# Two weight chunks of a decoder layer loaded as transfers of 112, 8, 4, 2, 1 and 1 partitions

## The chip, the cores and the metric

The kernel runs on the 8 cores of one Trainium2 chip. Each core has TensorE (PE, matmuls), VectorE (DVE), ScalarE (ACT), GpSimd (POOL) and SyncE (SP, which here only issues transfers), and 16 DMA engines that bring data from the chip's memory into its on-chip memory of 128 partitions. The metric is the device time of the slowest core in microseconds (us).

## The reference

One layer of a decoder with 256 tokens of width 1024, all in float32: one input projection, eight heads of causal attention beside a gated linear recurrence with a short convolution, an output projection, a layer norm, an MLP with a squared ReLU, and a second layer norm.

```
proj = x @ w_in                       # 1024 x 2560: q, k, v, recurrence, gate
attn = attention(q, k, v)             # 8 heads, causal, linear position bias
lru  = rg_lru(conv(xr)) * gelu(gr)
x    = layer_norm(alpha * x + concat(attn, lru) @ w_out)   # 1024 x 1024
h    = square(relu(x @ w_up + b_up))                       # 1024 x 4096
x    = layer_norm(alpha * x + h @ w_down + b_down)         # 4096 x 1024
```

## The kernel before

Each core computes 32 of the 256 tokens from the output projection on. All weights go to every core, in 46 chunks of 128 partitions x 2048 float32 (8192 bytes in a partition, 1 MB in a chunk): 0 to 9 are the input projection, 10 to 13 the output projection, 14 to 29 the MLP's first matrix (`w_up`), 30 to 45 its second (`w_dn`). The on-chip ring has 17 slots, and chunk n goes to slot n % 17.

SP issues everything in the order of the chunks. From chunk 17 on it first waits until PE has used the chunk that had the slot before (`used(n - RING)`). Each chunk is one transfer over 128 partitions, issued at L191, with a semaphore of its slot; `arrived(n)` gives the semaphore and the value that PE waits for, 16 for each time that the slot was filled. The last chunk is the exception: it is four transfers over all 128 partitions, cut by columns (L189). Between the first chunks three small transfers pass: `rows` (4 partitions), `par` (128 x 36) and `gates` (128 x 512).

PE takes the chunks in the same order. `up(u, k)` (L387) multiplies chunk 14 + 8u + k by the normalised rows: four matmuls of 512 columns, which the trace has as eight records. `down(f)` (L410) uses half a chunk, so chunk 30 + f // 2: four matmuls of 256 columns, eight records. From f = 24 to 28 four transposes with no use for the result (`keep_busy`, L419) follow each `down`. The last half chunk is used in three pieces. After the last `down` comes the second layer norm (L661, L625 to L640, L503, L506, L369 to L373) and the output's transfer (L195).

Of the kernel before, what the change touches and what calls it, by code (L numbers as in the profile page):

```python
# [35 lines left out]
KT = D // P  # L36
# [4 lines left out]
CHUNK = 2048  # L41
RING = 17
BLK = 64
WARM_FROM, WARM_TO, WARM = 24, FF // P - 3, 4
ALPHA = 2.0 ** 0.25
SCALE = DH ** -0.5
# [4 lines left out]
XR0, K0, Q0, V0, GR0, OUT0, UP0, DN0 = 0, 2, 4, 6, 8, 10, 14, 30  # L51
# [11 lines left out]
def hybrid_layer(nc, xt_d, w_in_d, w_out_d, w_up_d, w_dn_d, gate_d, par_d, rows_d, out_d):  # L63
    with ExitStack() as ctx:
# [3 lines left out]
        def sem(name):  # L68
            return ctx.enter_context(nc.semaphore(name))
# [45 lines left out]


        slot_in = [sem(f"slot_in{n}") for n in range(RING)]
        last_in = [sem(f"last_in{n}") for n in range(1 + len(LAST))]
        xt_in = sem("xt_in")
        par_in, rows_in, gate_in, out_done = sem("par_in"), sem("rows_in"), sem("gate_in"), sem("out_done")  # L120
# [23 lines left out]
        def slot(n):  # L144
            return ring[:, n % RING, :]

        def arrived(n):

            return slot_in[n % RING], 16 * (n // RING + 1)

        def used(n):

            if n < K0:
                return xr_ok, 2 * (n - XR0 + 1)
            if n < Q0:
                return k_ok, 2 * (n - K0 + 1)
            if n < V0:
                return q_ok, 1
            if n < GR0:
                return v_ok, 2  # L160
            if n < OUT0:
                return gr_ok, 1
            if n < UP0:
                return mix_used, n - OUT0 + 1
            if n < DN0:
                return up_used, n - UP0 + 1
            return down_used, n - DN0 + 1
# [4 lines left out]
        @block.sync  # L172
        def _(sy):

            sy.dma_start(xt[:, :, :], xt_d).then_inc(xt_in, 16)
            sy.dma_start(slot(0), w_in_d[0]).then_inc(slot_in[0], 16)
            sy.dma_start(rows, rows_d).then_inc(rows_in, 16)
            sy.dma_start(par[:, :], par_d).then_inc(par_in, 16)
            for n in range(1, N_CHUNKS):
                src = (w_in_d[n] if n < OUT0 else w_out_d[n - OUT0] if n < UP0 else w_up_d[n - UP0] if n < DN0  # L180
                       else w_dn_d[n - DN0])
                if n == RING - 2:
                    sy.wait_ge(spread_ok, N_ROWS // 512)
                if n >= RING:
                    sy.wait_ge(*used(n - RING))
                if n == N_CHUNKS - 1:

                    for h, c in enumerate([slice(0, D)] + [slice(D + G * a, D + G * b) for a, b in LAST]):
                        sy.dma_start(slot(n)[:, c], src[:, c]).then_inc(last_in[h], 16)  # L189
                else:  # L190
                    sy.dma_start(slot(n), src).then_inc(slot_in[n % RING], 16)  # L191
                if n == 1:
                    sy.dma_start(gate_c, gate_d).then_inc(gate_in, 16)
            sy.wait_ge(ln_ok, 2)
            sy.dma_start(out_d, y[:, :]).then_inc(out_done, 16)  # L195
            sy.wait_ge(out_done, 16)
# [3 lines left out]
        def _(pool):  # L200
# [23 lines left out]
            for h in range(2):  # L224
                r = slice(h * BLK, (h + 1) * BLK)
                if h == 1:
# [11 lines left out]
        def _(pe):  # L238
# [13 lines left out]
            for j in range(JT):  # L252
                pe.wait_ge(*arrived(XR0 + j // 2))
                if j == 2:
                    pe.wait_ge(spread_w_ok, 3)
                    pe.wait_ge(rows_in, 16)
                    spread_rows(0)
                if j >= 2:
                    pe.wait_ge(xr_out, j - 1)
                channels(XR0 + j // 2, j, bank[j % 2][:, 0:SEQ], xr_ok)  # L260

            def keys(j):
                pe.wait_ge(*arrived(K0 + j // 2))
                if j >= 2:
                    pe.wait_ge(k_out, j - 1)
                channels(K0 + j // 2, j, bank[2 + j % 2][:, 0:SEQ], k_ok)
# [20 lines left out]
            def own_rows(chunk, dst, done):  # L287

                for k in range(KT):
                    if k % 4 == 0:  # L290
                        pe.wait_ge(*arrived(chunk + k // 4))
                    w = slot(chunk + k // 4).rearrange("p (k c) -> p k c", k=4)
                    for g in range(G):
                        i = pe.matmul(dst[g * OWN:(g + 1) * OWN, 0:P], xt[:, k, FIRST_OWN:],  # L294
                                      w[:, k % 4, g * P:(g + 1) * P], start=k == 0, stop=k == KT - 1)
                i.then_inc(done, 1)
# [5 lines left out]
            for k in range(KT):  # L302
                g, b = divmod(k, 2)
# [77 lines left out]

            def up(u, k):

                pe.wait_ge(*arrived(UP0 + u * KT + k))
                w = slot(UP0 + u * KT + k).rearrange("p (g c) -> p g c", g=G)
                for g in range(G):
                    i = pe.matmul(bank[4 + u][g * OWN:(g + 1) * OWN, :], x1_t[:, k % 2, (k // 2) * OWN:(k // 2 + 1) * OWN],  # L387
                                  w[:, g, :], start=k == 0, stop=k == KT - 1)
                i.then_inc(up_used, 1)
# [7 lines left out]
            def down(f):  # L397

                n, last = DN0 + f // 2, f == FF // P - 1
                if n == N_CHUNKS - 1:  # L400
                    pe.wait_ge(last_in[f % 2], 16)
                elif f % 2 == 0:
                    pe.wait_ge(*arrived(n))
                w = slot(n)[:, (f % 2) * D:(f % 2 + 1) * D]
                u, g0, b = f // 16, f // 4 % 4, f % 4
                for m, (a, c) in enumerate(LAST if last else [(0, QW)]):
                    if m > 0:
                        pe.wait_ge(last_in[1 + m], 16)
                    for g in range(G):
                        i = pe.matmul(bank[1][g * OWN:(g + 1) * OWN, a:c], h_t[:, u, b, g0 * OWN:(g0 + 1) * OWN],  # L410
                                      w[:, G * a + g * (c - a):G * a + (g + 1) * (c - a)], start=f == 0,
                                      stop=last and c == QW)
                if f % 2 == 1:
                    i.then_inc(down_used, 1)
# [7 lines left out]
            for k in range(KT):  # L422
                up(0, k)
            for k in range(KT):
                up(1, k)
                if k == 2:
                    turn_h(0)
            pe.wait_ge(ht_out, 1)
            for f in range(FF // P):
                if f == 4:  # L430
                    turn_h(1)
                if f == 16:
                    pe.wait_ge(ht_out, 2)
                down(f)
                if WARM_FROM <= f < WARM_TO:
                    keep_busy(WARM)
# [239 lines left out]
def _layouts(inp):  # L676
# [11 lines left out]
        "gates": np.ascontiguousarray(np.stack([np.asarray(inp["w_rg"])[0], np.asarray(inp["w_ig"])[0]])  # L688
                                      .reshape(2, JT, P, BLK).transpose(2, 0, 1, 3)),
        "par": np.ascontiguousarray(np.concatenate(  # L690
# [41 lines left out]
```

## Time and profile before

| | us |
|---|---|
| three runs: median (lowest to highest) | 162.62 (162.16 to 162.89) |
| the profiled execution | 162.31 |
| its span on core 6, the slowest | 160.6 |
| spans of the eight cores | 157.9 to 160.6 |
| busy on core 6: PE, DVE, ACT, POOL | 122.3, 31.7, 30.2, 5.6 |
| PE's waits for `w_dn` transfers at L410 | 14.1 |
| read from the chip's memory on core 6 | 49.60 MB, 310 GB/s over the span |

The profile is of one execution. Times in it run from the start of the span of the core that is shown. PE is granted a clock between 0.50 and 1.00 of full speed; the DMA share is the mean over a core's 16 DMA engines, so that a share of 0.0625 is one engine at work.

### The profile page before, as it was taken

Reading aid. Unit: us, or ns where it says so; the run is one execution under the profiler, and the core shown is the slowest. Engines: PE = TensorE matmul, PEld = TensorE weight load, DVE = VectorE, ACT = ScalarE, POOL = GpSimd, SP = SyncE. Lnnn points to the kernel's source line nnn. Section 1 sums busy time; section 2 is a strip of 40 time slices with the busy share of each in tenths; the row PEclk is TensorE's granted clock in tenths of the full one; section 3 lists DMA queues with packets and bytes.
Section 4 is the critical chain, followed back from the end, with each engine's and each line's share of the span. In section 5 each row is a group of like instructions: output and inputs, shape, how many; then the busy total and the mean of one; then the engine's idle time right before and its main releaser. Section 6 shows DMA issues by size and latency. Waiting matters only on the chain.

```text
span 160.6 us, 2066 instructions; the slowest of 8 cores (157.9 to 160.6 us)
## 1 busy us (share of the span) xinstructions
PE 122.3 (76%) x890; PEld 65.1 (41%) x890; DVE 31.7 (20%) x87; ACT 30.2 (19%) x58; POOL 5.6 (3%) x21
## 2 busy tenths in 40 slices
PE   0029999999999899999669995456745856759971
PEld 0017868568888643456312220012211212214441
DVE  0007029940020466403320300021000000000013
ACT  3000020320499734344110010000100000000010
POOL 7000600000000000000000000000000000000000
PEclk9999999977999999999978987557555555555685
DMA  4999999999999999999999999999999999999500
GB/s 122 239 315 312 345 339 318 353 351 341 347 355 347 331 341 347 331 353 347 326 361 337 312 314 306 345 363 331 324 361 339 351 359 341 337 355 293 195 6 33
DMA packets 7649, 49.87 MB, mean 311 GB/s; under 512 B 980, under 2 KB 1364, under 8 KB 1748
## 3 DMA queue, kind: packets, MB, share of 16 engines
q1 hardware_dynamic: 7640, 49.74, 91.8%
q8 instruction: 7, 0.11, 0.4%
q14 instruction: 2, 0.02, 0.1%
HBM read 49.60 MB, written 0.13 MB: 310 GB/s over the span
## 4 chain that ended last, share of the span: by engine, by line
PE 49%; DMA 43%; SPq 3%; DVE 1%; ACT 1%; issue 1%; DVEq 0%
PE bank L248 21%; DMA ring<-w_dn_dram 20%; DMA ring<-w_up_dram 17%; PE bank L314 9%; DMA ring<-w_in_dram 6%; PE bank L410 4%; PE bank L241 3%; SPq L191 3%; PE bank L419 3%; PE bank L294 2%; PE bank L361 2%; PE bank L281 2%; PE bank L387 1%; PE bank L348 1%; PE bank L328 1%
## 5 line engine op out<-in xcount | busy, mean ns | idle before, releaser
L248 PE MATMUL bank<-xt,ring 128*128 128x256 f32 x128 | 33.3, 425 | 11.2 <-DMA ring<-w_in_dram 11.2
L410 PE MATMUL bank<-ring,decay 128*32 128x256 f32 (+2 forms) x272 | 28.9, 565 | 14.1 <-DMA ring<-w_dn_dram 14.1
L248 PEld LDWEIGHTS bank<-xt,ring 128*128 128x128 f32 x128 | 27.4, 216 | 17.2 <-issue 11.2
L387 PE MATMUL bank<-ring,root 128*32 128x512 f32 x128 | 19.4, 751 | 5.6 <-DMA ring<-w_up_dram 5.1
L410 PEld LDWEIGHTS bank<-ring,decay 128*32 128x32 f32 x272 | 9.3, 147 | 32.6 <-DMA ring<-w_dn_dram 21.7
L314 PE MATMUL bank<-ring,xt 128*128 128x512 f32 x32 | 14.2, 596 | 0.0
L387 PEld LDWEIGHTS bank<-ring,root 128*32 128x32 f32 x128 | 3.9, 124 | 18.7 <-DMA ring<-w_up_dram 9.8
L503 ACT ACTIVATE root<-kt,neg_local 128x256 f32<-128x256 f32 x2 | 1.0, 507 | 46.7 <-DVE neg_local L625 46.7
L661 DVE SCALAR_TENSOR_TENSOR kt<-root,bank 128x256 f32<-128x256 f32 x1 | 0.4, 422 | 46.5 <-PE bank L410 46.5
L314 PEld LDWEIGHTS bank<-ring,xt 128*128 128x128 f32 x32 | 5.9, 191 | 7.1 <-issue 7.1
L515 ACT COPY decay<-bank 128x512 f32<-128x512 f32 x2 | 1.2, 586 | 30.7 <-PE bank L394 30.7
L655 DVE TENSOR_TENSOR gate_r<-bank,spread 128x512 f32<-128x512 f32 x2 | 1.4, 692 | 24.3 <-PE bank L387 24.3
L563 DVE SCALAR_TENSOR_TENSOR xc<-xrp,par,xc 128x256 f32<-128x256 f32 x12 | 5.8, 485 | 0.4
L241 PE MATMUL bank<-ring,spread_w 4*128 4x512 f32 x10 | 4.8, 608 | 0.0
L419 PE MATMUL bank<-ident 128*128 128x128 f32 x20 | 4.7, 375 | 0.0
L419 PEld LDWEIGHTS bank<-ident 128*128 128x128 f32 x20 | 3.0, 188 | 3.4 <-issue 3.4
L454 ACT COPY xrp<-bank 128x256 f32<-128x256 f32 x4 | 1.5, 372 | 14.3 <-PE bank L248 14.3
L294 PE MATMUL bank<-ring,xt 128*32 128x128 f32 x128 | 3.9, 274 | 0.0
L579 DVE TENSOR_TENSOR gate_i<-gate_i,xc 128x1024 f32<-128x1024 f32 x1 | 1.2, 1224 | 13.4 <-ACT gate_i L469 13.4
L294 PEld LDWEIGHTS bank<-ring,xt 128*32 128x32 f32 x128 | 3.4, 110 | 1.1 <-issue 1.1
L361 PE MATMUL bank<-ring,cat 128*32 128x256 f32 x64 | 3.7, 380 | 0.0
L281 PE MATMUL bank<-xc,gate_w 128*128 128x256 f32 x16 | 3.6, 379 | 0.0
(113 smaller groups left out, 79.0 us busy)
## 6 DMA issues: line engine op xcount, KB each, us to landing
ring<-w_up_dram SPq DMA_DIRECT2D x16, 1024.0 KB, 26.0
ring<-w_dn_dram SPq DMA_DIRECT2D x15, 1024.0 KB, 32.8
ring<-w_in_dram SPq DMA_DIRECT2D x10, 1024.0 KB, 21.6
ring<-w_out_dram SPq DMA_DIRECT2D x4, 1024.0 KB, 34.2
xt<-xt_dram SPq DMA_DIRECT2D x1, 1024.0 KB, 6.6
ring<-w_dn_dram SPq DMA_DIRECT2D x1, 512.0 KB, 32.3
prob<-gates_dram SPq DMA_DIRECT2D x1, 256.0 KB, 12.6
ring<-w_dn_dram SPq DMA_DIRECT2D x1, 256.0 KB, 30.9
```

The costliest lines, as they stand in the source:

```text
L191: sy.dma_start(slot(n), src).then_inc(slot_in[n % RING], 16)
L241: pe.matmul(bank[2 + n][:, :], spread_w[:, :], rows[:, 512 * n:512 * (n + 1)], start=True, stop=True).then_inc(spread_ok, 1)
L248: i = pe.matmul(dst, w[:, j % 2, k, :], xt[:, k, :], start=k == 0, stop=k == KT - 1)
L281: i = pe.matmul(bank[(0, 1, 6, 7)[j]][:, n * SEQ:(n + 1) * SEQ], gate_w[:, n, j, :], xc[:, j * SEQ:(j + 1) * SEQ], start=True, stop=True)
L294: i = pe.matmul(dst[g * OWN:(g + 1) * OWN, 0:P], xt[:, k, FIRST_OWN:], w[:, k % 4, g * P:(g + 1) * P], start=k == 0, stop=k == KT - 1)
L314: i = pe.matmul(bank[4 + s][:, :], xt[:, k, s * P:(s + 1) * P], w[:, k % 4, :], start=k == 0, stop=k == KT - 1)
L328: i = pe.matmul(bank[2 + n][g * OWN:(g + 1) * OWN, 0:SEQ], qt[:, h, :], kt[:, h // 2, :], start=True, stop=True)
L361: i = pe.matmul(bank[3][g * OWN:(g + 1) * OWN, 0:QW], cat[:, k, :], w[:, n % 2, g * QW:(g + 1) * QW], start=n == 0, stop=n == KT - 1)
L387: i = pe.matmul(bank[4 + u][g * OWN:(g + 1) * OWN, :], x1_t[:, k % 2, (k // 2) * OWN:(k // 2 + 1) * OWN], w[:, g, :], start=k == 0, stop=k ...
L410: i = pe.matmul(bank[1][g * OWN:(g + 1) * OWN, a:c], h_t[:, u, b, g0 * OWN:(g0 + 1) * OWN], w[:, G * a + g * (c - a):G * a + (g + 1) * (c ...
L419: pe.transpose(bank[7][:, 0:P], ident[:, :], ident[:, :])
L563: V.scalar_tensor_tensor(dst, xrp[:, j, t:t + SEQ], par[:, c:c + 1], bias_t[:, j, :] if t == 0 else dst, ALU.mult, ALU.add).then_inc(conv_ ...
```

## The change

Chunks 22 and 40 are each loaded by six transfers over disjoint partitions, 112, 8, 4, 2, 1 and 1 of them, each with a semaphore of its own. PE waits for all six before it uses the chunk (`wait_arrived`). For the other chunks of the same slots (39, in the slot of 22) the awaited value is one filling lower. The data, the order of the chunks and all computation stay.

```diff
+CUT, SHARES = (22, 40), (0, 112, 120, 124, 126, 127, 128)
...
+        share_in = {n: [sem(f"share_in{n}_{a}") for a in SHARES[:-1]] for n in CUT}
...
+        def wait_arrived(engine, n):
+
+            if n in CUT:
+                for s in share_in[n]:
+                    engine.wait_ge(s, 16)
+            else:
+                before = sum(m % RING == n % RING and m < n for m in CUT)
+                engine.wait_ge(slot_in[n % RING], 16 * (n // RING + 1 - before))
...
+                elif n in CUT:
+
+                    for s, a, b in zip(share_in[n], SHARES, SHARES[1:]):
+                        sy.dma_start(slot(n)[a:b], src[a:b]).then_inc(s, 16)
                 else:
                     sy.dma_start(slot(n), src).then_inc(slot_in[n % RING], 16)
...
-                pe.wait_ge(*arrived(UP0 + u * KT + k))
+                wait_arrived(pe, UP0 + u * KT + k)
...
-                    pe.wait_ge(*arrived(n))
+                    wait_arrived(pe, n)
```

SP's queue around chunk 22 (the one that waits for `q_ok` second). The names are those of the semaphores that SP waits for. Before:

```order
L191 DMA ring<-w_up_dram 128x2048 [waits k_ok] x2
L191 DMA ring<-w_up_dram 128x2048 [waits q_ok] x2
L191 DMA ring<-w_up_dram 128x2048 [waits v_ok] x2
L191 DMA ring<-w_up_dram 128x2048 [waits gr_ok] x2
L191 DMA ring<-w_up_dram 128x2048 [waits mix_used] x3
```

and in the changed kernel:

```order
L206 DMA ring<-w_up_dram 128x2048 [waits k_ok] x2
L206 DMA ring<-w_up_dram 128x2048 [waits q_ok]
L204 DMA ring<-w_up_dram 112x2048 [waits q_ok]
L204 DMA ring<-w_up_dram 8x2048
L204 DMA ring<-w_up_dram 4x2048
L204 DMA ring<-w_up_dram 2x2048
L204 DMA ring<-w_up_dram 1x2048 x2
L206 DMA ring<-w_up_dram 128x2048 [waits v_ok] x2
```

Five transfers have come in between the large part of chunk 22 and SP's wait for `v_ok`. Chunk 40 is cut in the same way among the fifteen whole chunks of `w_dn`: nine of those that wait for `up_used`, its six parts, and four more.

PE's queue around chunk 40, where it is used (`slot_in5` is chunk 39's semaphore, `slot_in7` chunk 41's). Before:

```order
L410 MATMUL bank<-ring,decay 32x256 [waits slot_in5]
L410 MATMUL bank<-ring,decay 32x256 x7
L410 MATMUL bank<-ring,decay 32x256 [waits slot_in6]
L410 MATMUL bank<-ring,decay 32x256 x7
L410 MATMUL bank<-ring,decay 32x256 [waits slot_in7]
```

and in the changed kernel:

```order
L425 MATMUL bank<-ring,decay 32x256 [waits slot_in5]
L425 MATMUL bank<-ring,decay 32x256 x7
L425 MATMUL bank<-ring,decay 32x256 [waits share_in40_124,share_in40_126,share_in40_120,share_in40_127,share_in40_112,share_in40_0]
L425 MATMUL bank<-ring,decay 32x256 x7
L425 MATMUL bank<-ring,decay 32x256 [waits slot_in7]
```

The matmuls and their order are the same; one wait has become six. At chunk 22 (L387, now L402) it is the same.

## Rows read from the trace of the kernel before

**Rows 1.** Spans and mean granted clock of cores

```profile
core 0: 159.2 us, clock 0.820
core 1: 158.2 us, clock 0.793
...
core 4: 157.9 us, clock 0.807
...
core 6: 160.6 us, clock 0.799
```

**Rows 2.** The page's 40 slices of core 6: PE busy, PE clock, DMA

```profile
PE   0029999999999899999669995456745856759971
...
PEclk9999999977999999999978987557555555555685
DMA  4999999999999999999999999999999999999500
```

**Rows 3.** Chain that ended last, core 6: start us, us, what

```profile
78.16 27.27 DMA ring<-w_up_dram
...
111.97 32.76 DMA ring<-w_dn_dram
...
144.78 1.08 PE bank L410 x8
...
153.53 1.76 PE bank L410 x40
155.29 0.03 issue
```

**Rows 4.** Stretches, core 6: PE, PEld, DVE, ACT, POOL busy, PEclk, DMA share, GB/s

```profile
9.00:12.00 3.00, 0.81 (x2) 0.75 (x3) 0.00 (x0) 0.00 (x0) 0.00 (x0) 1.00 0.93 287
12.00:15.00 3.00, 3.00 (x8) 2.38 (x8) 2.03 (x13) 0.20 (x1) 0.00 (x0) 1.00 0.98 307
...
60.00:76.00 16.00, 15.75 (x171) 8.43 (x173) 5.70 (x15) 6.69 (x11) 0.00 (x0) 1.00 1.00 344
...
120.00:135.00 15.00, 9.67 (x80) 3.06 (x80) 0.00 (x0) 0.00 (x0) 0.00 (x0) 0.50 0.99 343
```

**Rows 5.** The same view, core 6, end of the stream

```profile
150.00:150.50 0.50, 0.50 (x3) 0.50 (x4) 0.00 (x0) 0.00 (x0) 0.00 (x0) 0.56 0.77 279
150.50:151.00 0.50, 0.50 (x7) 0.23 (x9) 0.00 (x0) 0.00 (x0) 0.00 (x0) 0.81 0.41 150
151.00:151.50 0.50, 0.50 (x9) 0.07 (x2) 0.00 (x0) 0.00 (x0) 0.00 (x0) 0.81 0.17 66
151.50:152.00 0.50, 0.50 (x5) 0.41 (x4) 0.00 (x0) 0.00 (x0) 0.00 (x0) 0.81 0.13 53
152.00:152.50 0.50, 0.50 (x10) 0.17 (x8) 0.00 (x0) 0.00 (x0) 0.00 (x0) 0.81 0.25 78
152.50:153.00 0.50, 0.50 (x10) 0.22 (x3) 0.00 (x0) 0.00 (x0) 0.00 (x0) 0.81 0.10 35
153.00:153.50 0.50, 0.50 (x8) 0.29 (x9) 0.00 (x0) 0.00 (x0) 0.00 (x0) 0.81 0.05 18
```

**Rows 6.** The same view, core 1, end of the stream

```profile
150.00:150.50 0.50, 0.50 (x10) 0.18 (x2) 0.00 (x0) 0.00 (x0) 0.00 (x0) 0.81 0.62 207
150.50:151.00 0.50, 0.50 (x5) 0.29 (x4) 0.00 (x0) 0.00 (x0) 0.00 (x0) 0.81 0.23 80
151.00:151.50 0.50, 0.50 (x9) 0.30 (x12) 0.00 (x0) 0.00 (x0) 0.00 (x0) 0.81 0.04 12
```

**Rows 7.** Chain that ended last, core 0

```profile
152.16 1.76 PE bank L410 x40
153.92 0.03 issue
```

**Rows 8.** SP: issues at 54.2 and 54.6 us, their landing, SP's longest slot wait

```profile
L191 SPq DMA_DIRECT2D ring<-w_up_dram x2: 328/382/436, 54.2 to 54.6; - x2
...
DMA to landing us min/median/max: 24.2/25.5/26.8
...
SPq L191 <- PE bank L314: 15.5, 1, 15.5
```

**Rows 9.** SP: issues of chunks 39 and 40, their landing

```profile
L191 SPq DMA_DIRECT2D ring<-w_dn_dram x2: 2102/2277/2452, 104.4 to 106.6; - x2
...
DMA to landing us min/median/max: 31.5/31.8/32.2
```

**Rows 10.** PE, instructions in order of time, core 6: start, us, idle before

```profile
82.22 11.67 PE L387 MATMUL bank<-ring,root 128*32 128x512 f32 x88 [0.46 <-ACT root L512]
...
138.78 1.94 PE L410 MATMUL bank<-ring,decay 128*32 128x256 f32 x16 [0.89 <-DMA ring<-w_dn_dram]
142.25 1.94 PE L410 MATMUL bank<-ring,decay 128*32 128x256 f32 x16 [1.54 <-DMA ring<-w_dn_dram]
```

## The prediction

> **What bounds the kernel now.** I read the spans first: eight cores of 157.9 to 160.6 us, core 6 the last [rows 1]. The profiled execution took 162.31 us, 1.71 us more than its span and 0.31 us under the median of 162.62; all sums below are made against 162.31. Next the slices of the page [rows 2]: the 16 DMA engines stand at nine tenths or more from the second slice to the last but three, while TensorE (PE) has room from the middle on. The chain [rows 3] says the same: from 78.16 us to 144.74 it is almost all weight transfers. The reader is to see that the kernel is a stream of 46 chunks of 1 MB and that its end is set by when the last chunks are in SBUF.
>
> Two things about the end of the stream matter. First its pace: in 60 to 76 and 120 to 135 us the engines' share is 1.00 and 0.99 and they move 344 and 343 GB/s [rows 4]. So a chunk takes 1.0486 MB / 344 GB/s = 3.05 us, and one row of 8192 bytes (one partition of a chunk) takes one engine 8192 B x 16 / 344 GB/s = 0.38 us; with 128 partitions over 16 engines that is eight rows for each. Second, its end is ragged. On core 6 the share falls to 0.41 in 150.5 to 151.0, and then runs on at 0.17, 0.13, 0.25, 0.10 and 0.05 to about 153.5 [rows 5]: one or two engines of 16 are still at work after the rest have finished. Summing share x 16 x 0.5 us from 150.0 on gives 0.77 + 0.41 + 0.17 + 0.13 + 0.25 + 0.10 + 0.05 = 1.88, so 15.0 engine-us. The last engine has 3.45 of them; the other fifteen share 11.6, so they end at 150.8 on average. The last engine is 2.65 us behind the mean of the others. On core 1 the same sum from 150.0 (0.62, 0.23, 0.04) is 7.1 engine-us with an end near 151.3: its last engine is 0.9 us behind the others' 150.4 [rows 6]. That is the difference between the slowest and a fast core, and it is what a change of shares can act on.
>
> What follows the last byte: on core 6 PE works without a pause from 144.78 to 155.29 us and starts its last piece (x40) at 153.53, with the last row landing at about the same time [rows 3, 5]. On core 0 the last piece starts at 152.16 and ends at 153.92 [rows 7]. [...]
>
> **The change part by part.**
>
> *The shares.* Chunks 22 and 40 go as 112 + 8 + 4 + 2 + 1 + 1 partitions. 112 is seven rows on each of 16 engines. The small ones I take to put one row on as many engines as they have partitions, always beginning with the same engine. Per cut chunk: engine 0 has 7 + 1 + 1 + 1 + 1 + 1 = 12 rows, engine 1 has 10, engines 2 and 3 have 9, engines 4 to 7 have 8 as before, engines 8 to 15 have 7. At 0.38 us a row that is +1.53, +0.76, +0.38, 0 and -0.38 us, and over both chunks +3.05, +1.53, +0.76, 0 and -0.76 us. The bytes are the same, so the mean end of all sixteen stays. No row names an engine; that the shares lie so is taken from the change as told.
>
> [...]
>
> *What the relief is worth.* If the late engine is among those with seven rows, it ends 0.76 us earlier, at 153.45 - 0.76 = 152.7. It is not worth more than that: two rows of the 368 that it moves are all it is spared. Bounds 0 to -0.76 us.
>
> *What the load is worth.* Engine 0 is, as far as rows show, one of the pack. It would end at 150.8 + 3.05 = 153.85 on core 6, 0.4 us after today's last; if it makes up half of the first cut's 1.53 us in the 70 us that remain, at 153.1, which is 0.35 us before it. An engine alone can go faster than 0.38 a row: in 151.5 to 152.0 two engines (0.13 x 16) moved 53 GB/s, so 0.32 us a row [rows 5]; whether it does so while all are busy no row shows. On core 1 engine 0 would end at 150.4 + 3.05 = 153.5, 2.2 us later than today's last, which lifts that core from 158.2 to about 160.4, still under core 6's 160.6. So the load does not move the slowest core much, but it brings all eight cores to the same height, and the slowest of eight equals takes the worst scatter.
>
> *SP's issues.* Ten more transfers. Chunk 22 is issued at 54.6 us in 0.44 us and lands 26.8 us later; SP then stands until 70.5 for its next slot [rows 8]. Five more issues of 0.33 to 0.44 us are about 2 us inside that pause: nothing. Chunk 40 is issued at 106.6, where an issue takes 2.45 us, and lands 32.2 us later [rows 9]. There an issue waits until the queue has room. If each of the five small ones took as long, chunk 41 would be issued 12.3 us later, from a lead of 32: nothing again. Without that lead it would be 12 us in full.
>
> *PE's waits.* The first matmul of each cut chunk waits for six semaphores in place of one. For chunk 22 this is free: PE runs through 88 matmul records from 82.22 without a wait, chunk 22's behind those of eight earlier chunks [rows 10]. Chunk 40 is used the moment it lands, 138.78, after 0.89 us of idling; five waits more cost at most some tenths, and the next chunk comes at 142.25, 1.5 us after PE is through [rows 10]. If chunk 40 is itself late by an overloaded engine, up to that 1.5 us stays in the same cover.
>
> *Small transfers in line.* Does a small transfer cost the queue more than its bytes? The nearest rows are 9 to 15 us, where three small ones pass (40, 18 and 256 KB): 287 and 307 GB/s against 344 [rows 4]. The missing bytes are 3 x 57 + 3 x 37 = 282 KB, 0.82 us, 0.27 us for each. Ten would cost 2.7 us at most. But these have packets of 144 and 2048 bytes, and the last chunk's pieces show no such loss, so I take zero, and keep 2.7 for the range. [...]
>
> *Sum.* -0.76 (relief) against +0.4 to -0.35 (load, on core 6), and some +0.3 for eight cores that now end together: 162.31 + 0.0 + 0.3, or about 0.1 us over the median of 162.62. I take 162.7.
>
> **The rivals.**
>
> *A, the forecast:* relief and load cancel, 162.7.
>
> *B, the relief holds:* the late engine has seven rows on the slow cores and engine 0 catches up. 162.62 - 0.76 = 161.9, a little less where the scatter helps. For it: a lag of 2.65 us on core 6 leaves room for part of engine 0's load. Against it: core 1's lag of 0.9 leaves none.
>
> *C, the other side, engine 0 becomes the last:* its place is the end of the stream on every core. It decides once 3.05 us plus engine 0's own stand passes the 2.65 us lag of the present last one. With all of the load kept (+0.4) and one engine of eight cores a further 1 us behind its pack (the kind of lag that rows 6 show in a good core), the last row lands 1.4 us later: 162.62 + 1.4 = 164.0. For it: 3.05 us is more than the gap already without scatter. Against: chunk 22 is 70 us before the end, time to catch up in.
>
> *D, the shares are not what is said:* single rows are spread over many engines, or another rule assigns them. Then nothing changes: 162.6.
>
> *E, each small transfer costs:* ten at half the bound, 1.35 us: 164.0, up to 165.3. [...]
>
> **How the numbers follow.** A 0.43, B 0.20, C 0.27, D 0.05, E 0.05. A measurement of this kernel can tell about 0.5%, 0.81 us, from no change. B reaches that bound in a little over half of its cases, 0.12; C and E lie beyond it, with a few cases of A: 0.35; the rest is 0.53. The range: down to B with the scatter of the runs before (162.16 to 162.89), 161.6; up to C with the same, 164.3. Beyond it lie E's worse half and some of C.
>
> **What would show it.** After the change the windows of the last 4 us tell most: relief right, if the last shares end before 152.7 on core 6; C right, if one engine (share 0.06) works on alone past 153.8, on the fast cores too. The spans of the cores should lie closer together than 157.9 to 160.6. The median time from issue to landing of the small transfers tells about E, with the GB/s around 79 to 84 and 136 to 140 us below 340. I would be wrong in A if an engine makes up its lag within a few chunks (then B), or if the engines' order on a core is by chance from run to run (then neither relief nor load has a fixed receiver).

## The result and the profile after

| | before | changed |
|---|---|---|
| median of the runs (lowest to highest), us | 162.69 (162.16 to 162.89) | 168.88 (167.72 to 170.83) |
| the profiled execution, us | 162.31 | 167.72 |
| spans of the eight cores, us | 157.9 to 160.6 | 162.4 to 165.9 |

The ratio is 1.037, with a 95% interval of 1.032 to 1.043: 6.2 us slower by the medians and 6.0 by the ratio, beyond the range that was given (161.6 to 164.3). The ratios in this text leave out executions in a slower state, in which the cores of one die show a lower granted clock and take longer; here that is the 170.83, with medians of 163.7 us at 0.802 over cores 0 to 3 and of 165.8 us at 0.787 over cores 4 to 7. In a later series the same kernel had 168.06 against 162.27, ratio 1.031 (1.024 to 1.038).

The spans of the profiled execution, as in [rows 1], show that no core escaped:

```profile
core 0: 162.5 us, clock 0.792
core 1: 164.6 us, clock 0.795
...
core 4: 165.9 us, clock 0.782
...
core 6: 162.4 us, clock 0.800
```

The page's slices of the changed kernel (core 4) show where. The first row is the share in which the DMA engines are busy, the second what they move in each slice of 4.15 us:

```profile
DMA  4999999999999999999999999999999999999400
GB/s 124 267 301 304 332 360 314 362 342 338 344 366 330 344 340 354 332 352 271 198 379 366 312 326 344 334 360 336 346 348 340 348 251 235 288 388 266 153 4 32
```

The reader is to see that the share never falls, but that the rate does, twice: 271 and 198 GB/s around 76 to 84 us, 251, 235 and 288 around 133 to 145. Those are the times at which chunks 22 and 40 are on their way. A view by stretches of the same core shows it more closely; columns as in [rows 4]:

```profile
76.00:84.00 8.00, 5.23 (x44) 2.09 (x37) 2.53 (x10) 1.23 (x4) 0.00 (x0) 0.76 1.00 222
84.00:88.00 4.00, 4.00 (x28) 1.01 (x24) 0.00 (x0) 0.00 (x0) 0.00 (x0) 0.63 1.01 414
133.00:141.00 8.00, 3.87 (x32) 1.29 (x32) 0.00 (x0) 0.00 (x0) 0.00 (x0) 0.50 1.01 241
```

and core 6 of the kernel before in the first and third of these stretches:

```profile
76.00:84.00 8.00, 5.23 (x60) 2.46 (x56) 2.53 (x10) 1.23 (x4) 0.00 (x0) 0.88 0.99 344
...
133.00:141.00 8.00, 5.80 (x48) 1.84 (x48) 0.00 (x0) 0.00 (x0) 0.00 (x0) 0.50 0.99 337
```

A share of 1.00 with 222 GB/s means that all 16 engines are at work and a row of 8192 bytes takes, on average over these 8 us, 8192 x 16 / 222 = 0.59 us in place of 0.38. This is a slowing of all engines, not one engine with too many rows. Over the eight cores the means of the last column are 341 and 342 GB/s before, 239 and 235 after. At each cut 8 us x 102 to 107 GB/s, about 0.84 MB, are missing: 2.4 us of the stream. Some comes back at once: in 84 to 88 us the rate is 414.

The chain and PE show how it reaches the end. PE in order of time, columns as in [rows 10], from chunk 39 on:

```profile
138.45 1.93 PE L425 MATMUL bank<-ring,decay 128*32 128x256 f32 x16 [2.59 <-DMA ring<-w_dn_dram]
145.56 1.94 PE L425 MATMUL bank<-ring,decay 128*32 128x256 f32 x16 [5.17 <-DMA ring<-w_dn_dram]
147.69 1.93 PE L425 MATMUL bank<-ring,decay 128*32 128x256 f32 x16 [0.20 <-DMA ring<-w_dn_dram]
150.25 1.08 PE L425 MATMUL bank<-ring,decay 128*32 128x256 f32 x8 [0.62 <-DMA ring<-w_dn_dram]
```

Chunk 40 is used at 145.56 (138.78 before, [rows 10]) after 5.17 us of waiting, chunk 42 at 150.25 (144.78 before, [rows 3]). The end of the stream, the counterpart of [rows 5]:

```profile
154.00:156.00 2.00, 2.00 (x15) 0.71 (x13) 0.00 (x0) 0.00 (x0) 0.00 (x0) 0.63 0.45 171
156.00:158.00 2.00, 2.00 (x21) 0.80 (x20) 0.00 (x0) 0.00 (x0) 0.00 (x0) 0.81 0.16 54
158.00:159.00 1.00, 1.00 (x15) 0.65 (x15) 0.00 (x0) 0.00 (x0) 0.00 (x0) 0.81 0.02 8
```

From 154 us on that is (0.45 x 2 + 0.16 x 2 + 0.02) x 16 = 19.8 engine-us. The last engine has 4.3 of them (to 158.3), so the other fifteen end at 155.0 on average. Before it was 150.8 for the fifteen and 153.45 for the last. So of the slowest core's 4.9 us at the last row, 4.2 are common to all engines and 0.7 is a wider gap of the last one. The prediction had weighed only that gap.

The trace also has the moment at which each engine completes its part of each transfer, 16 completions for a whole chunk. From these records one can work out when the mean engine is through with a chunk. Over the eight cores it is 2.6 us later than before at chunk 23, 1.3 at chunk 38, 4.5 at chunk 41 and 3.75 at the last piece; the last engine is 5.1 us later there. So about half of the first loss is made up again before the second cut, and a quarter of the second before the end.

### The profile page after: what moved, and what is told of

It reads as the page before. It is cut to its first block, busy times and chain, and to the rows that moved or that the text cites. A ratio compares the mean times of both kernels' runs of the same rounds, so it can differ in the third digit from the quotient of the medians.

```text
span 165.9 us, 2082 instructions; the slowest of 8 cores (162.4 to 165.9 us)
## 1 busy us (share of the span) xinstructions
PE 123.3 (74%) x890; PEld 64.7 (39%) x890; DVE 31.6 (19%) x87; ACT 30.2 (18%) x58; POOL 5.6 (3%) x21
## 4 chain that ended last, share of the span: by engine, by line
PE 46%; DMA 44%; SPq 5%; DVE 1%; issue 1%; ACT 1%; DVEq 0%
DMA ring<-w_dn_dram 20%; PE bank L263 19%; DMA ring<-w_up_dram 18%; PE bank L329 8%; DMA ring<-w_in_dram 6%; SPq L204 4%; PE bank L425 4%; PE bank L256 3%; PE bank L434 2%; PE bank L309 2%; PE bank L296 2%; PE bank L376 2%; PE bank L402 1%; PE bank L363 1%; PE bank L343 1%
## 5 line engine op out<-in xcount | busy, mean ns | idle before, releaser
L425 PE MATMUL bank<-ring,decay 128*32 128x256 f32 (+2 forms) x272 | 29.7, 577 | 18.2 <-DMA ring<-w_dn_dram 18.1
L263 PE MATMUL bank<-xt,ring 128*128 128x256 f32 x128 | 32.2, 415 | 11.3 <-DMA ring<-w_in_dram 11.3
L263 PEld LDWEIGHTS bank<-xt,ring 128*128 128x128 f32 x128 | 26.6, 210 | 17.0 <-issue 11.3
L402 PE MATMUL bank<-ring,root 128*32 128x512 f32 x128 | 20.5, 782 | 5.6 <-DMA ring<-w_up_dram 5.1
L402 PEld LDWEIGHTS bank<-ring,root 128*32 128x32 f32 x128 | 4.0, 129 | 19.9 <-DMA ring<-w_up_dram 10.3
## 6 DMA issues: line engine op xcount, KB each, us to landing
ring<-w_dn_dram SPq DMA_DIRECT2D x1, 896.0 KB, 34.9
```

The costliest lines, as they stand in the source:

```text
L263: i = pe.matmul(dst, w[:, j % 2, k, :], xt[:, k, :], start=k == 0, stop=k == KT - 1)
```

## The experiments

Three theories. **P, places:** what costs is which partitions a transfer covers: the rows of one over fewer than all 128 are slow on every engine. **L, load:** engine 0's twelve rows. **S** is the prediction's case E, a price of each small transfer.

All three are suppositions until a run bears on them. Engine 0 is the prediction's name for the engine that has a row of every small transfer. Ahead of the runs the author's estimates for P were 165.5 to 167 us for 112 and 16, 165 to 167 for the two halves, 164.5 to 166.5 for the middle 64 and 170 to 177 for eight times 16. They rest on a guess at how the places cost, and no run shows it.

In the summary "rate" is the mean over eight cores of the GB/s in 76 to 84 and in 133 to 141 us, from the same view as above. The ratios are against runs of the kernel before on the same chip.

| how chunks 22 and 40 are loaded | ratio (95% interval) | rate, GB/s |
|---|---|---|
| whole (before) | 1 | 341, 342 |
| 112, 8, 4, 2, 1, 1 (the change) | 1.037 (1.032 to 1.043) | 239, 235 |
| the change again | 1.031 (1.024 to 1.038) | 251, 254 |
| 112, 16 | 1.031 (1.024 to 1.038) | 234, 231 |
| 112, 16 again | 1.022 (1.016 to 1.029) | 267, 241 |
| 64, 64 | 1.033 (1.024 to 1.042) | 220, 228 |
| 64, 64 again | 1.039 (1.034 to 1.045) | 220, 214 |
| middle 64, 32, 32 | 1.018 (1.010 to 1.025) | 274, 278 |
| middle 64, 32, 32 again | 1.013 (1.006 to 1.019) | 269, 267 |
| eight times 16 | 1.035 (1.028 to 1.042) | 203, 226 |
| two halves by columns | 1.007 (1.004 to 1.010) | 322, 339 |
| six pieces by columns | 1.016 (1.010 to 1.022) | 300, 337 |
| whole, and ten small ones beside | 1.007 (1.003 to 1.012) | 335, 340 |
| whole, and rows for one engine beside | 1.042 (1.038 to 1.046) | 334, 335 |
| the change at 22 alone, both from a padded tensor | 1.017 (1.009 to 1.025) | 244, 345 |
| the change at 22 alone | 1.012 (1.006 to 1.017) | 237, 343 |
| the change at 40 alone | 1.013 (1.008 to 1.018) | 339, 254 |

The rate is a mean over 8 us, in which more than the cut chunk passes, and it differs from one execution of a kernel to the next (239 and 251 for the change). A sharper measure comes from the completions: the time from the mean engine's completion of one transfer to that of the next, as a mean over the eight cores. A whole chunk is eight rows on each engine.

| chunk 22 as | chunk 21, whole | parts of chunk 22, us | us a row | chunks 21 to 23 |
|---|---|---|---|---|
| whole (before) | 3.08 | 3.06 | 0.38 | 9.3 |
| the change | 3.55 | 4.08 for the 112 | 0.58 | 11.8 |
| 112, 16 | 3.69 | 4.26, 0.74 | 0.61, 0.74 | 11.9 |
| 64, 64 again | 3.98 | 2.68, 2.52 | 0.67, 0.63 | 12.4 |
| middle 64, 32, 32 again | 3.27 | 2.09, 1.36, 1.18 | 0.52, 0.68, 0.59 | 11.1 |
| eight times 16 | 4.12 | 0.62 to 0.81 each, 5.5 in all | 0.69 | 12.8 |
| two halves by columns | 3.12 | 2.47, 1.35 | 0.48 | 9.8 |

The chunk before the cut one is slowed too, though it is whole: the engines are some 3 us apart (2.5 to 3.2 us from the first to the last at chunk 21 of the kernel before), and the first are already in the cut chunk while the last are in the one before. In the second run of the halves the first engine is through with the first half 1.1 to 2.9 us before the last is through with chunk 21.

### Equal shares: 112 and 16

```diff
-CUT, SHARES = (22, 40), (0, 112, 120, 124, 126, 127, 128)
+CUT = {22: [(0, 112), (112, 128)], 40: [(0, 112), (112, 128)]}
...
-                    for s, a, b in zip(share_in[n], SHARES, SHARES[1:]):
+                    for s, (a, b) in zip(share_in[n], CUT[n]):
```

> Chunks 22 and 40 each as two transfers, of 112 and 16 partitions, so every engine has 7 + 1 = 8 rows: equal shares, and two transfers in place of six. [...] Theory L (load): what costs is engine 0's twelve rows, so with equal shares the time is that of before, 162.7, and the rate at the cut stays at 340. Theory S (small transfers cost the queue something each): one small one in place of five per chunk, at most 1 us over before.

167.6 us, ratio 1.031, 0.6 over the range for P, 165.5 to 167. Every engine has eight rows, yet the rate falls as in the change (234 and 231 GB/s). L as the main cause falls here: without any unequal share most of the loss is still there. Once more, beside the changed kernel on one chip:

> 112 and 16 partitions, equal shares of eight rows, once more, beside the changed kernel on the same chip. Theory P: 166.5 to 168.5, within 1.5 us of the changed kernel.

> The changed kernel once more, on the same chip as the run with equal shares, for the difference between the two. Theory P with a small part for L: 168 to 170, and 0 to 1.5 us over the run with equal shares. Theory L as the greater part: 3 us or more over it.

167.0 against 168.06, ratios 1.022 (1.016 to 1.029) and 1.031 (1.024 to 1.038). The unequal shares and the four further transfers together are worth about 1 us (1.4 by the ratios), and as the intervals overlap even that is not certain. The completions of the two profiled executions say the same: at the last piece the mean engine is 2.6 us later than before in both, the last engine 3.8 us with equal shares and 4.1 with the change's. The gap of the last engine thus widens with equal shares too.

### Two halves of 64

```diff
+CUT = {22: [(0, 64), (64, 128)], 40: [(0, 64), (64, 128)]}
```

> Chunks 22 and 40 each as two halves of 64 partitions, 4 + 4 rows for each engine: equal shares, no small transfer. [...] Theories L and S: 162.7, rate 340.

> Two halves of 64 neighbouring partitions once more, beside the version with the middle 64 first, on the same chip. Theory P: 167 to 170, the slower of the two.

Ratios 1.033 and 1.039. The first, some 168 us, was above the author's estimate of 165 to 167; the second kept to its range. By the completions the two halves take 2.68 + 2.52 = 5.2 us, against 3.06 for the whole chunk. The chunk before them is slower too, 3.98 in place of 3.08; the rates of 220 and 214 in the windows have both in them. No small transfer, no unequal share, and as slow as the change or slower. The slowest core of the second run, chunk 40's stretch:

```profile
133.00:141.00 8.00, 2.12 (x20) 0.68 (x16) 0.00 (x0) 0.00 (x0) 0.00 (x0) 0.50 0.99 196
```

### The same 64 partitions' worth, placed otherwise

```diff
+CUT = {22: [(32, 96), (0, 32), (96, 128)], 40: [(32, 96), (0, 32), (96, 128)]}
```

> Chunks 22 and 40 each as partitions 32 to 95 (four rows per engine), then 0 to 31 and 96 to 127 (two and two). Equal shares. [...] If the cost came from the number of partitions in a transfer rather than from which ones, this one with three pieces would be no faster than the halves: 170 or more.

> Partitions 32 to 95, then 0 to 31 and 96 to 127. Theory P: 164 to 166, at least 2 us under the two plain halves, though it has one transfer more per chunk.

164.7 and 164.8 us, ratios 1.018 and 1.013; on one chip with the plain halves it was 164.8 against 168.9. With one transfer more per chunk it loses a third as much by these ratios (1.3% against 3.9%), and by the completions about half as much at the two cuts (1.8 + 2.0 us against 3.2 + 3.9). What decides is which partitions a transfer spans: a row takes 0.52 us over the middle 64, and 0.67 and 0.63 over the plain halves. The totals kept to 164.5 to 166.5 and 164 to 166, which were estimates. No part of the chunk reached the 0.38 us a row of a whole one: after the 0.52 of the middle 64 the quarters took 0.68 and 0.59. Core 4 in the second run:

```profile
76.00:84.00 8.00, 5.23 (x48) 2.27 (x44) 2.53 (x10) 1.24 (x4) 0.00 (x0) 0.81 1.00 277
133.00:141.00 8.00, 3.87 (x32) 1.29 (x32) 0.00 (x0) 0.00 (x0) 0.00 (x0) 0.50 1.02 249
```

By the rate at chunk 22 the order of the kernels is before, middle 64, plain halves: 341, 269 and 220 GB/s. No run here shows why.

### Eight times 16

```diff
+CUT = {22: [(0, 16), (16, 32), (32, 48), (48, 64), (64, 80), (80, 96), (96, 112), (112, 128)], 40: [(0, 16), (16, 32), (32, 48), (48, 64), (64, 80), (80, 96), (96, 112), (112, 128)]}
```

> Chunks 22 and 40 each as eight transfers of 16 neighbouring partitions, one row on each engine, so equal shares of eight rows. [...] Theory S (a price of each small transfer, which the run with small transfers into a spare tile bounds at some 0.1 us each): 14 more transfers, 164 to 165, rate at the cut over 280 GB/s.

167.9 us, ratio 1.035, under the author's estimate for P of 170 to 177 and over the 164 to 165 of S: a miss for both. The rate is 203 and 226 GB/s and the total like that of 112 and 16. A row takes 0.69 us here, 0.67 and 0.63 in the halves of 64 and 0.61 in the 112 of two transfers. So P is right that the partitions of a transfer decide, but a row over 16 of them is hardly slower than one over 64: the author had taken the cost to grow further with fewer partitions, which was not shown, and what sets it is open.

### Is it the reading side?

```diff
+                    src = w_pad_d[(22, 40).index(n)][:, 0:CHUNK]
```

with chunk 22 cut as in the change and chunk 40 whole.

> Both chunks come from a tensor of their own whose rows are 9216 bytes apart in place of 8192. Chunk 22 is cut as in the change, chunk 40 is whole. A rival R to theory P: the cut is slow on the reading side, since seven rows of an engine lie in other places of the chip's memory than in a whole transfer. By R the other spacing changes the rate at chunk 22 markedly, and perhaps that at chunk 40. By P chunk 22 is as slow as in the changed kernel (220 to 260 GB/s for some 6 us) and chunk 40 shows nothing (340 GB/s), and the total lies about half way between before and the change, 164.5 to 166.

165.4 us, ratio 1.017 (1.009 to 1.025). Core 4:

```profile
76.00:84.00 8.00, 5.23 (x32) 1.89 (x28) 2.53 (x10) 1.24 (x4) 0.00 (x0) 0.70 1.02 242
133.00:141.00 8.00, 5.22 (x48) 1.45 (x39) 0.00 (x0) 0.00 (x0) 0.00 (x0) 0.50 1.01 348
```

The cut chunk is slow whatever the spacing of its source (244 GB/s over the cores, 239 in the change), the whole one is not (345). With chunk 22 cut in the same way and the usual spacing (last section of the experiments) the ratio is 1.012, and the intervals overlap. The reading side is not the cause, as far as a changed spacing can show it. In every run a row's place in the chip's memory moves together with its partition; no run moves one without the other, so that rival is made unlikely and not ruled out.

### Is it the cutting?

```diff
-                        sy.dma_start(slot(n)[a:b], src[a:b]).then_inc(s, 16)
+                        sy.dma_start(slot(n)[:, a:b], src[:, a:b]).then_inc(s, 16)
```

with a and b at 0, 1024, 1536, 1792, 1920, 1984, 2048 in the first run and at 0, 1024, 2048 in the second, so six and two transfers over all 128 partitions. P expected 162.3 to 163.3 us for the first.

> [...] PE waits for six semaphores as in the change. [...] If cutting into six, SP's ten further issues or PE's waits cost something: 164 or more.

> The cleaner control: chunks 22 and 40 each as two transfers over all 128 partitions, of 1024 columns each (rows of 4096 bytes). Set against the two halves by partitions (64 and 64, about 169), it has the same number of transfers and the same bytes in each; only the places differ. Theory P: 162.3 to 163.5. If it is the cutting in two that costs, 166 or more. The six column pieces cost 2.7 us; if that was due to their short rows (six times as many packets, down to 256 bytes), nothing of it is left here.

The first was meant as the control and failed as one: 165.5 us, ratio 1.016, over the 162.3 to 163.3 expected by P. It has six packets in place of one for each row of the cut chunks, some of 256 bytes, and short rows cost something themselves: by the completions at chunk 22 the last piece, eight rows of 256 bytes on each engine, takes 0.26 us, where 344 GB/s would give 0.1. The second is the clean one: two transfers over all 128 partitions, half a chunk in each, ratio 1.007 (1.004 to 1.010) and 163.56 us, just over the 163.5 expected. Set against the 1.039 of the halves by partitions, cutting in two costs some 1.1 us for both chunks together and the places about 5 us. Its core 4:

```profile
76.00:84.00 8.00, 5.23 (x61) 2.59 (x56) 2.53 (x10) 1.23 (x4) 0.00 (x0) 0.90 0.99 311
133.00:141.00 8.00, 3.87 (x32) 1.30 (x33) 0.00 (x0) 0.00 (x0) 0.00 (x0) 0.50 1.00 330
```

### Small transfers alone, and who is late

```diff
+                    sy.dma_start(slot(n), src).then_inc(share_in[n][0], 16)
+                    for s, (a, b) in zip(share_in[n][1:], CUT[n][1:]):
...
+                        sy.dma_start(spare[a - 112:b - 112, :], src[a:b, 0:512]).then_inc(s, 16)
```

> Chunks 22 and 40 are loaded whole, as before, and behind each go five transfers of 8, 4, 2, 1 and 1 partitions of 2048 bytes into a spare tile that nothing reads (32 KB more per chunk; PE does not wait for them). Theory S: the price of ten small transfers is here, 2 us or more over before. Theory P and L: the 32 KB are 0.1 us per chunk and 1.25 rows of load on engine 0, so 162.7 to 163.2.

Ratio 1.007 (1.003 to 1.012), some 1.2 us and 0.5 over what P and L allowed, with no dip of the rate (335 and 340 GB/s). So case E's price is some 0.12 us for each small transfer of 2048-byte rows.

This run also tells where the late engine lies. In the changed kernel's trace the five small transfers of a cut chunk have 8, 4, 2, 1 and 1 completions when the chunk lands (and one record more each, 0.4 to 3.2 us after the issue), so a transfer over 8 partitions is taken as the work of eight engines, and so on. That each goes to engines of the one before shows in the times of the run with small transfers alone. On core 1, behind chunk 22, completions of the eight at 78.94, 79.44, 80.21 and 80.36 us are followed by those of the four at 79.09, 79.59, 80.37 and 80.52; the one at 79.59 by one of the two at 79.75; and that by the single ones at 79.90 and 80.07: each 0.15 to 0.17 us later. Here are the last completions around chunk 22, worked out from the trace's records of completions, in us:

```
                        core 1   core 5   core 7
chunk 22, 16 engines    80.61    81.88    82.95
8 partitions            80.81    82.06    83.13
4 partitions            80.52    82.18    83.22
2 partitions            80.62    82.34    83.38
1 partition (first)     79.90    82.50    81.10
```

If the chunk's last engine is among the eight that have the next transfer too, that transfer ends 0.1 to 0.2 us behind the chunk. It does on seven of eight cores (0.18 to 0.20 us). At chunk 40, nearer the end, it does on five (0.16 to 0.22 us); on cores 0, 4 and 6 it ends 0.14 to 0.76 us ahead of the chunk, so that there the late engine is one of the other eight. On core 7 at chunk 22 the two-partition transfer also follows, but the one-partition one is 1.85 us ahead of the chunk: there the late engine is one of the first two and not the first. So the late engine lies more often among the engines whose shares the change left as they were or made larger than among the eight that it relieved, and it is not the same one on every core.

### Load on one engine alone

```diff
+                        sy.dma_start(spare[a:b, :], src[a:b, 0:512]).then_inc(s, 16)
```

with b = a + 1, for 16 rows behind chunk 22 and 8 behind chunk 40.

> Chunks 22 and 40 whole, and behind chunk 22 sixteen transfers, behind chunk 40 eight, of one partition and 2048 bytes each into a spare tile that nothing reads: 32 and 16 KB more on one engine alone (four rows and two), no row in another engine's place. PE does not wait for them. Theory L: engine 0 is late by 1.5 us from chunk 22 on and by up to 0.8 more from chunk 40 on, and becomes the last where the present last engine is less than that behind: 163 to 165. Theory P alone: 162.6 to 163.

169.1 us, ratio 1.042, far over what was expected; the rates stay at 334 and 335 GB/s. The end of its slowest core, core 7:

```profile
152.00:154.00 2.00, 2.00 (x16) 0.92 (x12) 0.00 (x0) 0.00 (x0) 0.00 (x0) 0.50 0.11 44
154.00:156.00 2.00, 2.00 (x16) 0.92 (x12) 0.00 (x0) 0.00 (x0) 0.00 (x0) 0.50 0.06 25
156.00:158.00 2.00, 2.00 (x20) 0.82 (x12) 0.00 (x0) 0.00 (x0) 0.00 (x0) 0.63 0.06 25
```

0.06 is one engine of 16, alone for 5.4 us (153.61 to 159.01 by the completions of the last piece) at 25 GB/s. Two readings. First, a one-partition transfer costs its engine more than its bytes: the sixteen behind chunk 22 follow each other on this core within 80.28 to 86.34 us, 0.40 us each on average, for 2048 bytes that at 344 GB/s over 16 engines are 0.1 us. Second, the lag is not made up: on core 7 the last engine is 3.1 us behind the second last at chunk 24 and still 3.6 at chunk 39, 47 us later; with the eight behind chunk 40 it is 5.4 us behind at the last piece. Load on one engine is still there at the end. L is therefore real as a mechanism; in the change it is small beside P, as the comparison with equal shares shows (less than half a us more for the last engine, about 1 us in the total).

### One chunk at a time, and a first try at a better kernel

> Only chunk 22 is cut, into the six transfers of the change; chunk 40 is whole. Theory P: the loss at each cut is its own, about half of the change's 6.2 us, so 164.5 to 166.5. If engine 0's load were the greater part and were made up in the 70 us that remain: 162.6 to 163.5.

> Only chunk 40 is cut, into the six transfers of the change; chunk 22 is whole. Theory P: this cut's own loss; with chunk 22 alone at +2.3 us and both at +6.2, it is +3 to +4: 165.5 to 167. It should cost more than chunk 22 alone, since the stream ends 15 us later and engines that were left behind have no time to be waited out. If both cuts cost the same, 164.7.

With only chunk 22 cut the ratio is 1.012 (1.006 to 1.017), with only chunk 40 it is 1.013 (1.008 to 1.018): 1.9 and 2.2 us. The 164.2 us of the second lie under the 165.5 to 167 expected, and that the later cut costs clearly more was not met. The sum, 4.1 us, is under what both cost together (5.0 and 6.0 us in the two comparisons).

> The kernel before, with one edit: the 4-partition transfer of the small rows (10 KB in each of four partitions), which gives four engines 1.25 rows more than the others, is issued from GpSimd in place of SP. If the engines that are late in the kernel before are the first four, and late because of that load (0.48 us by 0.38 us a row), and if the other queue puts it on other engines, the end comes up to 0.5 us sooner: 162.2 to 162.7. If their lag has another cause, nothing changes: 162.4 to 162.9. If the transfer lands later from GpSimd and the first matmuls wait, nothing changes either, as the stream of weights does not wait for them before chunk 15.

```diff
-            sy.dma_start(rows, rows_d).then_inc(rows_in, 16)
...
+            pool.dma_start(rows, rows_d).then_inc(rows_in, 16)
```

162.06 against 162.27 us, ratio 1.001 (0.998 to 1.005): no difference. The late engine's lag does not come from that small load, or the other queue did not take it away. No version here beats the kernel before.

## Why the prediction was wrong, step by step

- **What bounds the kernel** held: the stream sets the end, on all cores. The changed kernel is slower by what its stream lost, 5.3 us of span, with 4.9 us at the last row.
- **The shares** came out as taken: 8, 4, 2, 1 and 1 completions for the small transfers, each on engines of the one before (0.15 to 0.17 us apart on core 1 of the run with small transfers alone). Rival D falls with that.
- **The step that failed** is the cost of a row: each row was put at 0.38 us on whatever partition it lay, and "The bytes are the same, so the mean end of all sixteen stays". The mean end moved by 4.2 us on the slowest core and by 3.75 over the eight. A row costs 0.38 us in a transfer over all 128 partitions and 0.58 in the one over 112. 112 and 16 with equal shares shows it without any load, the middle 64 against the plain halves (0.52 us a row against 0.67 and 0.63) shows that the places decide. By what mechanism they do, no run shows.
- **Small transfers in line** were put at zero with 2.7 us as the bound. One reason given for the zero, that the last chunk's pieces show no loss, does not hold: by the completions of the kernel before, the mean engine takes 3.58 us for the four pieces, 3.05 for a whole chunk. The bound had the right object, a loss of the whole queue, but was taken from transfers that are small, not from large ones over part of the partitions; the price of smallness measured some 1.2 us, and the large part of the cut, 112, was given no price at all. All rows of the kernel before from which the pace was read are of 128-partition transfers; for another shape the trace had no row, and the sum carried the 0.38 over as if it had.
- **The relief**, 0 to -0.76 us, is not to be seen: no core ends sooner. In the run with small transfers alone the late engine is among the first eight, which were spared no row, on seven of eight cores at chunk 22 and on five at chunk 40. On core 7 of that run the late engine at chunk 22 is one of the two that the two-partition transfer has. Why an engine is late, no run shows.
- **The load on engine 0**, +0.4 to -0.35 us: the end of the range that let half of the first cut be made up was wrong, since a lag of one engine stays over 47 us (3.1 us at its start, 3.6 at its end, core 7 of the run with load on one engine). In the total the load and the further transfers are together worth about 1 us. That all cores would come to the same height was wrong as well: their spans lie 3.5 us apart, 2.7 before.
- **SP's issues** were rightly put at zero. Chunk 40's six issues took 0.29 to 2.33 us each, and its large part landed 34.9 us after its issue, so the lead never ran out. That an issue waits for room shows in the kernel before: over its eight cores, the 170 issues of whole chunks at whose end under 9.4 MB were on their way took 0.44 us in the median, the 140 with 9.8 MB or more 2.6 us.
- **PE's waits** likewise: what PE waits for before chunk 40 (5.17 us) is data, not the number of semaphores: the last part of the chunk is complete at 145.42, and PE starts at 145.56.
- **The rivals.** C had the right sign, but its mechanism (engine 0 last) explains the small part. E had the right kind of mechanism, a loss of the whole queue, with the wrong carrier and a chance of 0.05. Its sign, a rate under 340 GB/s at the cuts, came true and would have misled: small transfers alone leave 335 and 340 GB/s, the change 239 and 235. The lower end of the range, 161.6, is not what its own working gives (161.9 less 0.46 is 161.4); nothing turned on it.

## What to carry to other kernels

When a transfer's partition range changes, its pace can change too, even if bytes, engines and shares are equal. Here a row of 8192 bytes took 0.38 us over 128 partitions, 0.61 in the 112 of 112 and 16, and 0.67 and 0.63 in the halves of 64, so the duration from the 128-partition transfers could not be carried over to 112 or 64. A full DMA share said only that the engines were busy: 1.00 stood beside 344 GB/s and beside 222, so read the GB/s beside it. In this stream, full to the end, an engine left behind stayed behind, by 3.1 us at chunk 24 and 3.6 at chunk 39, so extra rows on one engine are to be counted at the end.

## What the runs showed of the hardware that was not expected

After each dip the stream ran faster than in its steady part: in 84 to 88 us of the changed kernel at 414 GB/s on core 4, and at 408 to 420 on every one of the eight cores at once, against 344; and after the second dip, in 144 to 148 us, at 401 to 420 on all eight. So the 344 of the steady stream is not a ceiling that holds at every moment. What grants the faster four us is open; the first gave back about 0.3 of the 0.84 MB lost.

A cut chunk also slows the whole chunk ahead of it in the queue, 3.98 us in place of 3.08 before the halves of 64, as the engines, 3.4 to 5.6 us apart there from the first to the last, are not all in the same transfer.
